# Recurrence projections one pair of channel blocks ahead, convolution taps from PSUM

**Trace summary.** The page is one execution under the profiler, slowest core; times in us unless marked ns, Lnnn a source line. Parts: engine busy times, 40 slices in busy tenths (PEclk is TensorE's granted clock), DMA queues, the critical chain, the costliest instruction groups (busy, mean ns, idle before and its releaser), DMA issues.

```text
span 3023.6 us, 50831 instructions; the slowest of 8 cores (3015.7 to 3023.6 us)
## 1 busy us (share of the span) xinstructions
PE 2604.3 (86%) x13056; PEld 1271.0 (42%) x13056; DVE 2118.6 (70%) x3469; ACT 1700.0 (56%) x2641; POOL 1394.7 (46%) x1437
## 2 busy tenths in 40 slices
PE   0237999999999899998989999998999999998997
PEld 0013444444444444444444444444444444444443
DVE  2064686877878777777777777786878777786664
ACT  0144756647465665747566574756566474756641
POOL 1043454544455454445545444444545445454531
PEclk9668999999999999999999999999999999999998
DMA  9998455555555564554646455554555455554443
GB/s 143 155 151 202 133 173 166 178 165 174 175 161 178 161 183 152 181 168 154 202 144 192 147 180 170 157 192 148 184 161 183 163 173 180 151 164 156 138 139 102
DMA packets 233301, 497.08 MB, mean 164 GB/s; under 512 B 25280, under 2 KB 25408, under 8 KB 233024
## 3 DMA queue, kind: packets, MB, share of 16 engines
q1 hardware_dynamic: 222336, 472.34, 49.7%
q0 software_dynamic: 10688, 21.50, 6.3%
HBM read 448.12 MB, written 85.98 MB: 177 GB/s over the span
## 4 chain that ended last, share of the span: by engine, by line
PE 36%; issue 17%; DVE 16%; ACT 12%; POOL 8%; DMA 6%; SPq 2%; DVEq 1%; ACTq 0%; POOLq 0%
PE pb L393 16%; PE pb L413 10%; DVE wkA L763 7%; DMA hscr<-xa 6%; PE pb L492 5%; POOL retT L1047 3%; POOL wkB L1011 2%; POOL grs L1039 2%; ACT wkB L571 2%; ACT wkA L533 1%; DVE ob L863 1%; ACT L577 1%; SPq L1126 1%; PE pb L459 1%; DVE wkB L771 1%
## 5 line engine op out<-in xcount | busy, mean ns | idle before, releaser
L393 PE MATMUL pb<-hT,ring 128*128 128x512 bf16 x5120 | 1179.8, 386 | 1.0 <-ACT hT L505 1.0
L393 PEld LDWEIGHTS pb<-hT,ring 128*128 128x128 bf16 x5120 | 508.4, 99 | 595.5 <-issue 47.0
L763 DVE SCALAR_TENSOR_TENSOR wkA<-wkA,vecs_sb 128x512 f32<-128x512 f32 x384 | 424.6, 1119 | 309.0 <-ACT wkA L533 302.4
L413 PE MATMUL pb<-ring,hT 128*128 128x512 bf16 x2048 | 471.6, 381 | 0.0
L1026 POOL TENSOR_TENSOR mrg<-wkC 128x512 bf16<-128x512 f32 x128 | 213.3, 1667 | 398.4 <-DVE wkC L791 398.4
L1011 POOL TENSOR_TENSOR wkB<-wkB 128x512 f32<-128x512 f32 x128 | 191.8, 1498 | 267.1 <-DVE wkB L771 267.1
L413 PEld LDWEIGHTS pb<-ring,hT 128*128 128x128 bf16 x2048 | 198.8, 98 | 208.5 <-issue 4.0
L393 PE MATMUL pb<-retT,ring 128*128 128x512 bf16 x1024 | 266.4, 407 | 23.2 <-POOL retT L1047 23.1
L1039 POOL TENSOR_TENSOR grs<-gve,mhalf 128x2 f32<-128x2 f32 x128 | 144.1, 1126 | 250.5 <-DVE gng L855 250.5
L540 ACT CAST wkA<-wkA 128x512 bf16<-128x512 f32 x128 | 79.1, 618 | 315.2 <-DVE wkA L763 315.2
L1031 POOL TENSOR_TENSOR qk<-wkA 128x512 bf16<-128x512 f32 x128 | 204.0, 1593 | 106.0 <-DVE wkA L811 106.0
(11 more groups left out here) (99 smaller groups left out, 4154.0 us busy)
## 6 DMA issues: line engine op xcount, KB each, us to landing
ring<-wscr SPq DMA_DIRECT2D x1152, 256.0 KB, 3.0
xa<-x SPq DMA_DIRECT2D x64, 512.0 KB, 3.8
hscr<-xa SPq DMA_DIRECT2D x64, 512.0 KB, 4.0
rot<-rot SPq DMA_DIRECT2D x128, 256.0 KB, 3.6
ob<-hscr SPq DMA_DIRECT2D x64, 512.0 KB, 4.2
out<-ob SPq DMA_DIRECT2D x64, 512.0 KB, 3.0
wscr<-wpack POOLq DMA_DIRECT2D x18, 1024.0 KB, 51.2
wout_sb<-wout POOLq DMA_DIRECT2D x1, 2048.0 KB, 23.8
```

The source lines that it names most:

```text
L393: o = e.matmul(b[:], w[0][:, kc * 128:(kc + 1) * 128], rhs(kc), start=kc == 0, stop=kc == 7)
L413: o = e.matmul(b[:], hT[t % 3][:, kc, s * 128:(s + 1) * 128], w[kc // 2][:, (kc % 2) * 512:(kc % 2) * 512 + 512], start=kc == 0, stop=kc == 7)
L763: e.scalar_tensor_tensor(xc[c % 2], xl[c % 2][:, tap:tap + 512], vecs[:, vi, c:c + 1], xc[c % 2], ALU.mult, ALU.add).then_inc(d_cv, 1)
```

**Starting point.**

- time, median of 3 runs: 3025.59 us (3025.31 to 3046.32)
- the profiled execution's own time: 3025.57 us
- its span on the slowest core (all: 3015.7 to 3023.6): 3023.6 us
- TensorE (PE) busy: 2604.3 us, 86%
- VectorE (DVE) busy: 2118.6 us, 70%
- ScalarE (ACT) busy: 1700.0 us, 56%
- GpSimd (POOL) busy: 1394.7 us, 46%
- mean granted TensorE clock, by core: 0.958 to 0.962
- one pass of the outer loop, in the middle: about 176 us

**Computes.**

```python
h = layer_norm(x, ln_in_g, ln_in_b)                     # (8, 8192, 1024), float32
q, k, v, g_ret, x_lru, g_lru, m_ret, m_lru = split(h @ w_in)
ret = head_group_norm(chunk_retention(rotary(q), rotary(k), v), ret_gn_g, ret_gn_b)
ret_branch = (silu(g_ret) * ret) @ w_ret_proj
# causal depthwise convolution of width 4, along the frames
xc = conv_b + sum(pad(x_lru, 3)[:, t:t + s] * conv_w[t] for t in range(4))
# RG-LRU, in 8 blocks of 128 channels
r = sigmoid(xc @ w_a + b_a);  i = sigmoid(xc @ w_x + b_x)
log_a = -8 * r * softplus(-lam);  a = exp(log_a)
u = sqrt(-expm1(2 * log_a)) * (i * xc)
hl[s] = a[s] * hl[s - 1] + u[s]                         # scan over the frames
lru_branch = (silu(g_lru) * hl) @ w_lru_proj
merged = sigmoid(m_ret + b0) * ret_branch + sigmoid(m_lru + b1) * lru_branch
out = layer_norm(alpha * h + merged @ w_out, ln_out_g, ln_out_b)
```

**Modification.** XL of a pair is now issued one phase earlier: pairs 1 to 3 in the phase before theirs, and pair 0 at the end of the retention part of the pass before. RA and RI follow directly on the first products of their phase, and GL moves ahead of PL. The three taps read the PSUM bank of XL in place of a copy in SBUF; the columns that reach over the tile's left edge come as three small operations from `hist`, three columns per block that ScalarE copies from PSUM and that alternate between two buffers. The 512-column copy on ScalarE and the two small copies on GpSimd (`xl0_`, `hist_`) are gone. The XL bank is free when the taps are done. The operations of a phase on ScalarE, VectorE and GpSimd are put in a new order, the gate tile `ti` moves to other space, and the operations `u_`, `lru_`, `ta_`, `scan_` of a pair stand in the pair's own phase and no longer among those of the next.

```diff
@@ order_of_items, one phase p
             eput("MR", c0)
-            dput("XL", c0)
+            dput("RA", c0)
+            dput("RI", c0)
...
-            dput("XL", c1)
-            if p and isA:
+            elif isA:
                 put("TA", a, (p - 1) * 2)
                 put("TA", a, (p - 1) * 2 + 1)
             eput("ML", c0)
+            dput("RA", c1)
+            dput("RI", c1)
+            if p and isA:
+                put("loadx", a, p - 1)
+            if p < 3:
+                dput("XL", c0 + 2)
+                dput("XL", c1 + 2)
             eput("MR", c1)
             eput("ML", c1)
             eput("PR", c0)
-            if p and isA:
-                put("loadx", a, p - 1)
-            dput("RA", c0)
-            dput("RI", c0)
-            eput("PL", c0)
-            dput("RA", c1)
-            dput("RI", c1)
-            eput("PR", c1)
             dput("GL", c0)
             dput("GL", c1)
+            eput("PL", c0)
+            eput("PR", c1)
             eput("PL", c1)
@@ order_of_items, retention step b = 7
+                if isA:
+                    put("XL", a, 0)
+                dput("O", 7)
                 dput("G", 5)
-                dput("O", 7)
+                if isA:
+                    put("XL", a, 1)
                 dput("G", 6)
                 dput("G", 7)
@@ bank_left
                 elif k == "XL":
-                    e.wait_ge(a_xc, g)
+                    e.wait_ge(d_cv, 6 * g)
@@ ScalarE
-            def xl_(t, c):
+            def xc_(t, c):
...
-                e.copy(xl[c % 2][:, 3:515], src).then_inc(a_xl, 1)
-                e.activation(xc[c % 2], src, AF.Identity, bias=vecs[:, V_CB, c:c + 1], scale=vecs[:, V_CW3, c:c + 1]).then_inc(a_xc, 1)
...
+                e.copy(hist[t % 2][:, c, :], src[:, 509:512]).then_inc(a_hist, 1)
+                e.activation(xc[c % 2], src[:], AF.Identity, bias=vecs[:, V_CB, c:c + 1], scale=vecs[:, V_CW3, c:c + 1]).then_inc(a_xc, 1)
@@ ScalarE, one phase: the new order
+                        tai_(t, c0)
...
+                        av_(t, c0)
...
                         tl_(m, c0)
...
+                        tai_(t, c1)
+                        av_(t, c1)
+                        sq_(t, c0)
+                        sq_(t, c1)
+                        if p < 3:
+                            xc_(t, c0 + 2)
+                            xc_(t, c1 + 2)
+                            xcb_(t, c0 + 2)
+                        tgl_(t, c0)
+                        tgl_(t, c1)
+                        if p < 3:
+                            xcb_(t, c1 + 2)
                     if isE:
                         tr_(m, c1)
                         tl_(m, c1)
@@ VectorE
-            def cv_(t, c, j):
...
+            def cv_(t, c):
...
+                o, x, h = xc[c % 2], pb[plan.bank[("XL", t, c)]], hist[(t + 1) % 2]
+                e.wait_ge(a_xc, g + 1)
+                e.scalar_tensor_tensor(o[:, 1:512], x[:, 0:511], vecs[:, V_CW2, c:c + 1], o[:, 1:512], ALU.mult, ALU.add).then_inc(d_cv, 1)
...
+                e.scalar_tensor_tensor(o[:, 0:1], h[:, c, 2:3], vecs[:, V_CW2, c:c + 1], o[:, 0:1], ALU.mult, ALU.add).then_inc(d_cv, 1)
...
+                e.scalar_tensor_tensor(o[:, 2:512], x[:, 0:510], vecs[:, V_CW1, c:c + 1], o[:, 2:512], ALU.mult, ALU.add).then_inc(d_cv, 1)
...
+                e.scalar_tensor_tensor(o[:, 0:2], h[:, c, 1:3], vecs[:, V_CW1, c:c + 1], o[:, 0:2], ALU.mult, ALU.add).then_inc(d_cv, 1)
...
+                e.scalar_tensor_tensor(o[:, 3:512], x[:, 0:509], vecs[:, V_CW0, c:c + 1], o[:, 3:512], ALU.mult, ALU.add).then_inc(d_cv, 1)
...
+                e.scalar_tensor_tensor(o[:, 0:3], h[:, c, 0:3], vecs[:, V_CW0, c:c + 1], o[:, 0:3], ALU.mult, ALU.add).then_inc(d_cv, 1)
@@ VectorE, one phase: the new order
                     if isD:
                         ti_(t, c0)
                     if isA:
                         h1_(a, p)
...
+                    if isD:
+                        ti_(t, c1)
                     if isA:
                         h2_(a, p)
                     if isD:
...
+                        ta_(t, c0)
+                        ta_(t, c1)
+                        if p < 3:
+                            cv_(t, c0 + 2)
+                        scan_(t, c0)
                     if isE:
+                        tr_(m, c0)
+                    if isD:
+                        if p < 3:
+                            cv_(t, c1 + 2)
+                        scan_(t, c1)
+                    if isE:
+                        tl_(m, c0)
                         tr_(m, c1)
@@ VectorE, retention step b = 7
+                    if isA and b == 7:
+                        cv_(a, 0)
+                        cv_(a, 1)
@@ GpSimd, one phase: the new order
+                    if isD:
+                        u_(t, c0)
+                        u_(t, c1)
+                        lru_(t, c0)
+                        lru_(t, c1)
                     if isE:
                         mrg_(m, c0)
```

More of the change, by code:

```diff
@@ L282, in build_program @@
         mrg = T("mrg", [128, 8, TM], BF16)
-        hist = T("hist", [128, 8, 3], F32)
+        hist = [T("hist%d" % i, [128, 8, 3], F32) for i in range(2)]
         carry = T("carry", [128, 8], F32)
         yn = [T("yn%d" % i, [128, 512], F32) for i in range(2)]
-        wkA = T("wkA", [128, 2576], F32)
+        wkA = T("wkA", [128, 2560], F32)
         wkB = T("wkB", [128, 4096], F32)
         wkC = T("wkC", [128, 2048], F32)
-        xl = [wkA[:, 0:515], wkA[:, 516:1031]]
-        xc = [wkA[:, 1032:1544], wkA[:, 1544:2056]]
-        xcb = [wkA[:, 2056:2312].bitcast(BF16), wkA[:, 2312:2568].bitcast(BF16)]
+        xc = [wkA[:, 0:512], wkA[:, 512:1024]]
+        xcb = [wkA[:, 2048:2304].bitcast(BF16), wkA[:, 2304:2560].bitcast(BF16)]
         ta = [wkB[:, 0:512], wkB[:, 512:1024]]
         av = [wkB[:, 1024:1536], wkB[:, 1536:2048]]
-        ti = [wkB[:, 2048:2560], wkB[:, 2560:3072]]
+        ti = [wkA[:, 1024:1536], wkA[:, 1536:2048]]
         tgl = [wkB[:, 3072:3584], wkB[:, 3584:4096]]
@@ L309, in build_program @@
             "p_TA p_QK p_V p_T p_S p_K p_O p_G p_X p_XL p_GL p_RA p_RI p_MR p_ML p_PR p_PL p_F")
-        a_lam, a_hT, a_v, a_qkT, a_Sb, a_xh, a_tg, a_yn, a_xl, a_xc, a_xcb, a_tgl, a_ta, a_ti, a_av, a_t2, a_sq, a_tr, a_tl = sems(
-            "a_lam a_hT a_v a_qkT a_Sb a_xh a_tg a_yn a_xl a_xc a_xcb a_tgl a_ta a_ti a_av a_t2 a_sq a_tr a_tl")
+        a_lam, a_hT, a_v, a_qkT, a_Sb, a_xh, a_tg, a_yn, a_xc, a_hist, a_xcb, a_tgl, a_ta, a_ti, a_av, a_t2, a_sq, a_tr, a_tl = sems(
+            "a_lam a_hT a_v a_qkT a_Sb a_xh a_tg a_yn a_xc a_hist a_xcb a_tgl a_ta a_ti a_av a_t2 a_sq a_tr a_tl")
         d_init, d_dq, d_st, d_mv, d_lve, d_h1, d_h2, d_rot, d_sT, d_S, d_gst, d_gmv, d_gv = sems(
@@ L317, in build_program @@
             "d_cv d_ti d_ta d_scan d_tr d_tl d_f1 d_fst d_fmv d_fve d_f2 d_f3")
-        g_init, g_lrs, g_rot, g_grs, g_gs, g_ret, g_xl0, g_hist, g_u, g_carry, g_lru, g_mrg, g_frs = sems(
-            "g_init g_lrs g_rot g_grs g_gs g_ret g_xl0 g_hist g_u g_carry g_lru g_mrg g_frs")
+        g_init, g_lrs, g_rot, g_grs, g_gs, g_ret, g_u, g_carry, g_lru, g_mrg, g_frs = sems(
+            "g_init g_lrs g_rot g_grs g_gs g_ret g_u g_carry g_lru g_mrg g_frs")
         q_const, q_const2, q_rgw, q_wout = sems("q_const q_const2 q_rgw q_wout")
@@ L526, in xl_ @@
                     e.wait_ge(d_ti, g - 1)
-                    e.wait_ge(g_hist, g - 1)
                 elif t:
@@ L530, in xl_ @@
                 e.wait_ge(p_XL, g + 1)
-                src = pb[plan.bank[("XL", t, c)]][:]
-                e.copy(xl[c % 2][:, 3:515], src).then_inc(a_xl, 1)
-                e.activation(xc[c % 2], src, AF.Identity, bias=vecs[:, V_CB, c:c + 1], scale=vecs[:, V_CW3, c:c + 1]).then_inc(a_xc, 1)
+                src = pb[plan.bank[("XL", t, c)]]
+                if t >= 2:
+                    e.wait_ge(d_cv, 6 * ((t - 1) * 8 + c + 1))
+                e.copy(hist[t % 2][:, c, :], src[:, 509:512]).then_inc(a_hist, 1)
+                e.activation(xc[c % 2], src[:], AF.Identity, bias=vecs[:, V_CB, c:c + 1], scale=vecs[:, V_CW3, c:c + 1]).then_inc(a_xc, 1)
             def xcb_(t, c):
@@ L538, in xcb_ @@
                     e.wait_ge(p_RI, g - 1)
-                e.wait_ge(d_cv, 3 * g + 3)
+                e.wait_ge(d_cv, 6 * g + 6)
                 e.copy(xcb[c % 2], xc[c % 2]).then_inc(a_xcb, 1)
@@ L563, in tai_ @@
                 if c < 2 and t:
-                    e.wait_ge(g_ret, t * 8)
+                    e.wait_ge(g_rot, t * 8)
                 e.wait_ge(p_RI, g + 1)
@@ L630, in act_program @@
                     if isD:
-                        xl_(t, c0)
+                        tai_(t, c0)
                     if isE and p == 0:
@@ L644, in act_program @@
                         tl_(m, c0)
+                    if isE and p == 0:
+                        yn_(m, 6)
+                        yn_(m, 7)
                     if isD:
-                        xcb_(t, c0)
```

(131 more changed lines are left out.)

**Estimate beforehand.** Bound by TensorE (busy 86%) and, in the phases, the chain feeding RA and RI: 139 us of waits plus about 30 of clock, less 62, less some 15, gives about 92 us less, 2934 us; 8 in 10 for 2865 to 3000.

**After the run.** The edit saved 0.74% of the run time.

The changed kernel takes 3004.24 us (median of 7 runs, 3003.73 to 3006.46) against 3025.59 us before. The ratio is 0.9926, with a 95% interval of 0.9912 to 0.9939: faster by 0.7%, where 2934 us (3%) was forecast. Some timed runs of this study were disturbed, which lifts a few medians; ratios leave those runs out, and the profiled executions quoted are undisturbed.

The account below looks back on a forecast made before the run.

Parts of the forecast that it names:

- The waits for the cast, 139.1 us, go.: TensorE at RA and RI: casting the convolved block a whole phase early removes all 139.1 us of waits for it.
- A new wait takes 1.3 us back in three phases of a pass, 62 us in all, at MR of the next phase.: Next MR reuses MR c1's bank, read behind the cast of c1+2: some 19 us chain, phase about 24 us, 62 us lost.
- VectorE's work gets shorter: the taps save 1.3 us per block, and three edge operations give back 0.5 us.: Convolution on VectorE: three taps reading PSUM save 1.3 us per block; three edge operations return about 0.5 us, an estimate.
- About 30 us of clock comes back.: TensorE projections behind cast waits ran 3.45 us against 1.89, read as clock giving way; about 30 us returns without the waits.
- 15 us are lost in the retention part.: Retention part: XL and two convolutions now stand there, costing some 15 us; the state cast's 32.0 us of waits stay.

**Why the prediction was wrong.**

The direction held: 3004.24 us against 3025.59 us, ratio 0.9926. The size did not: about 92 us less was forecast and 21 us came, outside the range of 2865 to 3000 us.

**The main cause.** Running XL one phase ahead took away the wait of the gate products for the cast, and a phase then met three laps through ScalarE, VectorE and GpSimd, that is, buffers that come free only after a round through these engines. The second phase of a pass took 24.5 to 24.7 us as long as one of these rounds was left, where TensorE's own work in it is 22.5 us. One lap runs through the PSUM bank that PL c1 shares with XL c1+2 and that the taps now hold. One runs through the bank of MR c1, which ScalarE reads behind the cast of c1+2. One runs through the two tiles of the merge, which GpSimd frees behind VectorE's taps and scans. In the phases of one pass TensorE waited 7.6 us for the taps, where it had waited 6.5 us for the cast; over the whole run the waits for the taps are 113.1 us. A pass took 173.6 us after 174.1 us. With the bank of PL c1 changed the ratio to the kernel before was 0.9794, with four merge tiles in place of two 0.9863, with that bank changed and the tanh of MR c1 ahead of the cast 0.9778. With all three edits together it was 0.9439 (2861.66 us), with no work taken away: phases of 22.5 us and a pass of 163.2 us. So the laps cost about 10 us of each pass (173.6 less 163.2).

**"The waits for the cast, 139.1 us, go."** In the steady passes they did: behind the first 340 us they fell from 101.0 to 11.6 us. The other 38 us lay in the first 340 us, where TensorE waited no less after the change (204 us) than before (197 us): its wait for the input norm fell from 146.1 to 78.6 us and one wait of 70.0 us at the gate products appeared. So about 101 us were to be had in the passes, and not 139. All waits of TensorE behind the first 340 us together fell from 200.9 to 177.5 us, which is about the 21 us that the change gained.

**"A new wait takes 1.3 us back in three phases of a pass, 62 us in all, at MR of the next phase."** This is the step that failed most, in its size and its place. The chain was the right one, from the gate products through ScalarE and VectorE to the tanh behind the cast. Added up as some 19 us, it measured 19.0 us (RI c1 at 1567.74 us to the end of that tanh at 1586.78). But it was not the first to bind. The bank of XL c1+2 is reused one output sooner, by PL c1, and is held by the same chain; there TensorE waited 7.6 us in a pass where 3.9 us was forecast, 113.1 us in all. The predicted wait appeared (80.5 us in total) when PL c1 was given another bank. The merge lap was not seen at all. And the phases, all counted as 24 us, measured 30.7, 24.5 and 26.3 us from RA to RA, where the kernel with all laps cut took 26.1, 22.5 and 22.5 us: 10.4 us in a pass, and not 3.9.

**"VectorE's work gets shorter: the taps save 1.3 us per block, and three edge operations give back 0.5 us."** The first half came near, the second did not. The three taps took 2.2 us after 3.4 us, 1.2 us less. A tap in SBUF had a mean of 1126 ns but a median of 752 ns, and took up to 1755 ns; a tap on PSUM took 742 ns, so the saving was that of the slow cases and not of the form. The edge operations, whose 0.5 us no row had shown, took 1.26 us per block (608 + 443 + 206 ns), so a block went from 3.3 to 3.5 us. That the whole chain still measured 19.0 us was luck, since this part of it was priced too low. Leaving the edge operations out, with everything else as changed, gave a ratio of 0.9582 (2908.21 us), 3.4% of the time before on top of the change's own 0.7%: they stand on all three laps.

**"About 30 us of clock comes back."** It did not. TensorE still stood still for 2 to 3 us in a phase, and eight products behind such a wait took 3.56 us for 1.89, at a granted clock of 0.50. In one pass the granted clock of the phases went from 0.98 to 0.97 and that of the retention part from 0.98 to 1.00; the mean stayed at 0.96. With all laps cut it was 0.972 to 0.975.

**"15 us are lost in the retention part."** It became 1.4 us longer (69.9 to 71.3 us in one pass), some 20 us over the run. But it took in two projections, 3.5 us of TensorE's work that the phases gave up, so beyond that nothing was lost there. The waits for the cast of the state, 32.0 us before, which were to stay, are gone.

What stays open: how much each half of the change, the earlier projection and the taps on PSUM, would do without the other. Neither was tried alone. Nor was the early tanh taken back out of the kernel with all laps cut, or GpSimd's merge put ahead of its product with the scan, behind which it waits in the change (1588.18 us, its last input ready at 1587.27).

**What to carry to other kernels.**

When work is moved ahead to take a wait away, walk every buffer round its lap: who frees it, what that engine does first, and what frees it in turn, for banks and for tiles on engines that look idle. If two or three laps are within a microsecond of each other, cutting one moves the wait and gains a part (here 0.6% or 1.3% of the time), and cutting all of them gains much more (4.9%); compare the length of the stage across experiments, and not the size of one wait. A mean of durations can mix held-up and free cases: look at the median too, and at what the neighbour did in the slow ones. Small operations on a shared path need a price of their own, measured where they will stand.

**What was unexpected of the hardware.**

An operation of VectorE on two columns can take as long as one on 512. With both tensors in SBUF, the two-column edge operation took 0.84 us while GpSimd multiplied a tile; free of GpSimd, the edge operations took 0.20 us. The taps that read PSUM kept their 0.73 to 0.75 us in either case, also the one at 1578.57 us, all of which lies within two GpSimd products (1577.10 to 1579.85 us). The timeline of VectorE in the changed kernel (start, us, operation) has, beside the held one shown with the result:

```profile
1578.57 0.74 DVE L782 SCALAR_TENSOR_TENSOR wkA<-pb,vecs_sb,wkA 128x510 f32<-128x510 f32 x1
...
1583.02 0.20 DVE L780 SCALAR_TENSOR_TENSOR wkA<-hist,vecs_sb,wkA 128x1 f32<-128x1 f32 x1
...
1584.62 0.73 DVE L786 SCALAR_TENSOR_TENSOR wkA<-pb,vecs_sb,wkA 128x509 f32<-128x509 f32 x1
```

The GpSimd operation ran from 1583.42 to 1584.69 us, and the two-column operation, begun at 1583.86, ended at 1584.70, with it. In the profile of before, the same holds up a whole tap: one that began at 1601.02 us took 1.69 us, with a GpSimd product running from 1599.91 to 1602.16 us. The Trainium skill, page "SBUF — State Buffer", section "SBUF: two separate sides", calls the port pair that GpSimd shares with VectorE "an exclusive lock, not a bandwidth split", and counts VectorE's operations with two SBUF inputs among those that need it. The trace agrees: the two-column operation ends with GpSimd's, at 1584.70 us, and the 512-column tap 0.55 us behind it, at 1602.71 us.

Fewer such meetings are the likely reason for most of VectorE's smaller busy time: the product `ta` had a mean of 1217 ns before and 688 ns after, with the same operands, 68 us over 128 of them, and the product `ti` 1091 and 716 ns (its tile moved), 48 us: together 116 us, where VectorE's busy time fell by 138 us in all.
